# A hybrid decoder layer on eight cores: x tokens issued from the GpSimd queue, other PSUM banks at the FFN borders, first-half copies on two engines, and dilated queries sorted by GpSimd

### Which function is being tuned?

```python
DILATED_PATTERNS = ((128, 1), (512, 4), (2048, 16))   # window, dilation
def dilated_branch(q, k, v, rel_bias, window, dilation):
    # query t attends to t - j*dilation, j = 0..window/dilation
    qs = split(q)                      # residue classes mod dilation
    kk, vv = with_prev(split(k)), with_prev(split(v))
    s = einsum('bhrnqd,bhrnkd->bhrnqk', qs, kk) * Dh ** -0.5 + bias
    ...
def reference(x, mem, ...):
    h = rmsnorm(x, g_mix_pre)
    ...                                # o_fox and o_dil from h @ w_in
    x = x + rmsnorm(merge_heads(concat([o_fox, o_dil])) @ w_out, g_mix_post)
    h, hm = rmsnorm(x, g_xattn_pre), rmsnorm(mem, g_mem)
    x = x + rmsnorm(memory_cross_attention(h, hm, ...), g_xattn_post)
    h = rmsnorm(x, g_ffn_pre)
    y = (silu(h @ w_gate) * (h @ w_up)) @ w_down
    x = x + rmsnorm(y, g_ffn_post)
```

### What does the change do?

1. The x tokens of blocks 1 to 3 are issued from GpSimd's queue, which also stores the outputs: block 1's at the start of the tail, those of a later block right after the stores of the block two before it. SyncE's tail queue then holds only FFN weights. Block 0's x tokens have a semaphore of their own.
2. In blocks 1 to 3 the gate and up tiles 0 and 1 are written to banks 4 to 7 (the front's), tiles 2 and 3 wait for the four norm steps that free banks 0 to 3, and the front waits before its first uses of banks 4 to 7 there.
3. The first down half's four copies out of PSUM are split: VectorE copies tiles 0 and 2, ScalarE 1 and 3.
4. GpSimd copies each round's dilated queries into sorted order: for dilation 16 in all rounds (a new buffer DQ16), for dilation 4 in rounds 1 to 7 (in QS[0], which is idle after slot 8). TensorE's moving reads of these units are then contiguous. The keys stay strided.

```diff
--- before.py
+++ after.py
@@ -196,6 +196,8 @@
         WC8 = [ar.alloc(32, F32).rearrange("p (h t) -> p h t", t=4) for _ in range(2)]
         RW = [ar.alloc(32, F32).rearrange("p (h t) -> p h t", t=4) for _ in range(2)]
         RCF = ar.alloc(8, F32)
+        DQ16 = ar.alloc(CH, BF16)
+        DQ4 = QS[0]
         QX0 = QX[0].rearrange("p h n -> p (h n)").bitcast(F32)
         AG = QX0[:, 0:OC]
         DF = [QX0[:, OC * (i + 1):OC * (i + 2)] for i in range(2)]
@@ -282,9 +284,11 @@
         d_ag, d_df, v_fin, t_to, v_to = sem("d_ag"), [sem(f"d_df{i}") for i in range(2)], sem("v_fin"), sem("t_to"), sem("v_to")
         d_r = [sem(f"d_r{i}") for i in range(8)]
         g_wb = sem("g_wb")
+        p_q16, p_q4 = sem("p_q16"), sem("p_q4")
         d_dk, d_vd, v_b, v_acc, a_ld, a_rd, v_otd = (sem("d_dk"), sem("d_vd"), sem("v_b"), sem("v_acc"), sem("a_ld"),
                                                      sem("a_rd"), sem("v_otd"))
 
+        d_xf = sem("d_xf")
         d_gp, d_wt, d_mem, d_wo, d_wxm = sem("d_gp"), sem("d_wt"), sem("d_mem"), sem("d_wo"), sem("d_wxm")
         d_x2 = [sem(f"d_x2{i}") for i in range(2)]
         d_wc = [sem(f"d_wc{i}") for i in range(NWC)]
@@ -299,7 +303,7 @@
                                                      sem("t_om"), sem("v_rcpm"), sem("v_omt"))
         a_sqf, a_lnf, a_rsf, v_tnf, v_xf, g_out = (sem("a_sqf"), sem("a_lnf"), sem("a_rsf"), sem("v_tnf"),
                                                    sem("v_xf"), sem("g_out"))
-        v_y0, a_sq0, v_ssf = sem("v_y0"), sem("a_sq0"), sem("v_ssf")
+        v_y0, a_y0, a_sq0, v_ssf = sem("v_y0"), sem("a_y0"), sem("a_sq0"), sem("v_ssf")
 
 
 
@@ -555,6 +559,12 @@
         def y_bank(tb, t):
             return YB if tb else 2 * (t % 2)
 
+        def g_bank(tb, j):
+            return PSB[4 + 2 * j] if tb and j < 2 else G_ps2[j % 2]
+
+        def u_bank(tb, j):
+            return PSB[5 + 2 * j] if tb and j < 2 else U_ps2[j % 2]
+
         def wc_gate(tb, j):
             return 88 * tb + 2 * j
 
@@ -658,7 +668,7 @@
                 e.dma_start(out=WXK, in_=Wxk_b.rearrange("(k p) n -> p k n", p=128)).then_inc(d_wxm, 16)
                 e.dma_start(out=WXV, in_=Wxv_b.rearrange("(k p) n -> p k n", p=128)).then_inc(d_wxm, 16)
                 for t in range(4):
-                    e.dma_start(out=X2[0][:, t, :], in_=x_own[128 * t:128 * (t + 1), :]).then_inc(d_x2[0], 16)
+                    e.dma_start(out=X2[0][:, t, :], in_=x_own[128 * t:128 * (t + 1), :]).then_inc(d_xf, 16)
 
             def last_loads():
                 e.wait_ge(t_g, NB)
@@ -731,19 +741,10 @@
                     e.wait_ge(t_wc, c - NWC + 1)
                 e.dma_start(out=WC[c % NWC][:, 0:src.shape[-1]], in_=src).then_inc(d_wc[c % NWC], 16)
 
-            def x_loads(tb):
-                if tb >= 2:
-                    e.wait_ge(g_out, 64 * (tb - 1))
-                for t in range(4):
-                    gt = 4 * tb + t
-                    e.dma_start(out=X2[tb % 2][:, t, :], in_=x_own[128 * gt:128 * (gt + 1), :]).then_inc(d_x2[tb % 2], 16)
-
             for tb in range(4):
                 for j in range(NJ):
                     weights(wc_gate(tb, j), Wg_b[128 * j:128 * (j + 1), :])
                     weights(wc_up(tb, j), Wu_b[128 * j:128 * (j + 1), :])
-                    if j == 2 and tb + 1 < 4:
-                        x_loads(tb + 1)
                 for hh in range(2):
                     for j in range(NJ):
                         weights(wc_down(tb, hh, j), Wd_b[128 * j:128 * (j + 1), 512 * hh:512 * (hh + 1)])
@@ -840,6 +841,10 @@
                 m, i = d // NDIL, d % NDIL
                 if i == 0:
                     e.wait_ge(d_dk, 32 * (m + 1))
+                if i == 4 and m >= 1:
+                    e.wait_ge(p_q4, m)
+                if i == 8:
+                    e.wait_ge(p_q16, m + 1)
                 dd = dil_d(i)
                 for hh in range(2):
                     rows = slice(64 * hh, 64 * hh + 64)
@@ -852,6 +857,9 @@
                         KV = K.rearrange("p (t n r) -> p t r n", t=6, r=4)
                         QV = Q.rearrange("p (t n r) -> p t r n", t=2, r=4)
                         qa, qb, qm = QV[:, 0, i - 4, :], QV[:, 1, i - 4, :], QV[:, :, i - 4, :]
+                        if m >= 1:
+                            c0 = 256 * (i - 4)
+                            qa, qb, qm = DQ4[rows, c0:c0 + 128], DQ4[rows, c0 + 128:c0 + 256], DQ4[rows, c0:c0 + 256]
                         kp, km, kc = KV[:, 3, i - 4, :], KV[:, 4, i - 4, :], KV[:, 5, i - 4, :]
                     else:
                         break
@@ -865,7 +873,7 @@
                             for hh in range(2):
                                 rows = slice(64 * hh, 64 * hh + 64)
                                 KV = DKT[rows, :].rearrange("p (n r) -> p r n", r=16)
-                                QV = DQT[rows, :].rearrange("p (n r) -> p r n", r=16)
+                                QV = DQ16[rows, :].rearrange("p (r n) -> p r n", r=16)
                                 c0 = 512 * hh + 128 * j + 64 * part
                                 mm = e.matmul(S_ps[u % 2][:, c0:c0 + 64], KV[:, r, 64 * part:64 * part + 128], QV[:, r, :],
                                               start=True, stop=True)
@@ -1568,7 +1576,7 @@
                     if u == out0_at(t, "add"):
                         n, Tn = norm0["post", t], Tn2[t % 2]
                         e.wait_ge(d_gp, 32)
-                        e.wait_ge(d_x2[0], 64)
+                        e.wait_ge(d_xf, 64)
                         e.wait_ge(a_rs, n + 1)
                         e.scalar_tensor_tensor(out=Tn, in0=Tn, scalar=SSd4[n % 4][:, 3:4], in1=GPOST[:, 0, :], op0=ALU.mult,
                                                op1=ALU.mult).then_inc(v_tn, 1)
@@ -1741,12 +1749,25 @@
                 e.indirect_dma_start(out=AG, out_offset=None, in_=CAP_s,
                                      in_offset=bass.IndirectOffsetOnAxis(ap=GIDX[:, g:g + 1], axis=0)).then_inc(d_ag, 16)
 
+            def sorted_queries(m):
+                e.wait_ge(d_dk, 32 * (m + 1))
+                if m >= 1:
+                    e.wait_ge(t_qk, max(d_at[NDIL * m - 1] + 1, slot_end[8]))
+                    e.tensor_copy(out=DQ4.rearrange("p (r t n) -> p r t n", r=4, t=2),
+                                  in_=DQT.rearrange("p (t n r) -> p r t n", t=2, r=4)).then_inc(p_q4, 1)
+                e.tensor_copy(out=DQ16.rearrange("p (r n) -> p r n", r=16),
+                              in_=DQT.rearrange("p (n r) -> p r n", r=16)).then_inc(p_q16, 1)
+
+            sorted_at = {slot_start[2]: 0, slot_start[9] + 2: 1}
+            sorted_at.update({dil_end[m - 1] + 4: m for m in range(2, 8)})
             load(0)
             squares(0)
             load(1)
             load(2)
             wait_own(e)
             for u in range(NU):
+                if u in sorted_at:
+                    sorted_queries(sorted_at[u])
                 for k, b, i in items_at.get(u - 1, ()):
                     if k == "St" and b + 1 < NB:
                         squares(b + 1)
@@ -1783,6 +1804,9 @@
                                 n = post_no(tb, "post0", t)
                                 if n >= 1:
                                     e.wait_ge(v_tn, n)
+                                if tb >= 2 and t == 0:
+                                    e.wait_ge(a_sg, NJ * (tb - 1) + 1)
+                                    e.wait_ge(v_at, NJ * (tb - 1) + 1)
                                 gt = 4 * tb + t
                                 for kc in range(8):
                                     mm = e.matmul(PSB[YB + hh], OTall[:, kc, 128 * gt:128 * (gt + 1)],
@@ -1790,6 +1814,9 @@
                                 if hh == 1:
                                     mm.then_inc(t_y, 1)
                         if k == pre1_at(t, "turn"):
+                            if tb >= 2 and t == 0:
+                                e.wait_ge(a_sg, NJ * (tb - 1) + 2)
+                                e.wait_ge(v_at, NJ * (tb - 1) + 2)
                             transposes(pre_no(tb, "pre1", t))
                     if k == query_at("matmul"):
                         e.wait_ge(ht_in, pre_no(tb, "pre1", 3) + 1)
@@ -1840,23 +1867,23 @@
                     J = NJ * tb + j
                     c = wc_gate(tb, j)
                     e.wait_ge(d_wc[c % NWC], 16 * (c // NWC + 1))
-                    if j >= 2:
+                    if tb and 2 <= j < 4:
+                        e.wait_ge(v_tnf, 4 * (tb - 1) + 2 * j - 3)
+                    elif j >= 2:
                         e.wait_ge(a_sg, J - 1)
-                    elif tb >= 1:
-                        e.wait_ge(v_tnf, 4 * (tb - 1) + 2 * j + 1)
                     for kc in range(8):
-                        mm = e.matmul(G_ps2[j % 2], WC[c % NWC][:, 128 * kc:128 * (kc + 1)], HT3[:, kc, :],
+                        mm = e.matmul(g_bank(tb, j), WC[c % NWC][:, 128 * kc:128 * (kc + 1)], HT3[:, kc, :],
```

(47 more changed lines are left out.)

### Where does the old version spend its time?

The page is one execution under the profiler, slowest core; times in us unless marked ns, Lnnn a source line. Parts: engine busy times, 40 slices in busy tenths (PEclk is TensorE's granted clock), DMA queues, the critical chain, the costliest instruction groups (busy, mean ns, idle before and its releaser), DMA issues.

```text
span 2598.3 us, 57137 instructions; the slowest of 8 cores (2565.9 to 2598.3 us)
## 1 busy us (share of the span) xinstructions
PE 2282.5 (88%) x20500; PEld 1163.0 (45%) x20500; DVE 1104.6 (43%) x1543; ACT 1585.7 (61%) x2149; POOL 388.4 (15%) x252
## 2 busy tenths in 40 slices
PE   3999998999999998988889889889759979989896
PEld 1444444555555554554545445445424334334342
DVE  3323431334344345454454554544643443533512
ACT  2321127688888886776867768677776436545411
POOL 3341101221221221112111221110000000000000
PEclk9889989999999998998999989899979989989998
DMA  9862241143345542644413214212213343343453
GB/s 205 185 116 41 62 114 38 46 91 71 72 84 92 96 91 56 124 101 67 94 22 93 69 22 96 41 39 93 87 66 94 106 162 98 107 161 103 138 157 117
DMA packets 180509, 241.62 MB, mean 93 GB/s; under 512 B 47632, under 2 KB 127888, under 8 KB 179344
## 3 DMA queue, kind: packets, MB, share of 16 engines
q1 hardware_dynamic: 107088, 155.62, 19.1%
q0 software_dynamic: 47808, 76.06, 18.0%
q10 hardware_dynamic: 25344, 6.29, 1.1%
HBM read 261.22 MB, written 63.73 MB: 125 GB/s over the span
## 4 chain that ended last, share of the span: by engine, by line
PE 70%; issue 10%; DVE 9%; ACT 8%; DMA 2%; SPq 1%; DVEq 0%; POOL 0%; ACTq 0%; POOLq 0%
PE psall L895 9%; PE psall L994 8%; PE psall L1082 7%; PE psall L1074 7%; PE psall L784 7%; PE psall L1873 5%; PE psall L1848 5%; PE psall L791 5%; PE psall L1859 4%; ACT arena L1187 4%; PE psall L900 2%; PE psall L870 1%; DVE arena L1538 1%; DVE arena L2032 1%; PE psall L1788 1%
## 5 line engine op out<-in xcount | busy, mean ns | idle before, releaser
L1187 ACT ACTIVATE arena<-psall 128x1024 bf16<-128x1024 f32 x960 | 940.6, 1023 | 273.4 <-PE psall L895 269.0
L994 PEld LDWEIGHTS psall<-arena 128*128 128x128 bf16 x8256 | 370.0, 99 | 192.5 <-issue 46.4
L895 PE MATMUL psall<-arena 64*128 64x512 bf16 (+3 forms) x2112 | 381.5, 389 | 53.6 <-ACT arena L1187 38.4
L994 PE MATMUL psall<-arena 128*128 128x65 bf16 x8256 | 407.0, 196 | 10.4 <-issue 4.2
L1074 PE MATMUL psall<-arena 128*128 128x512 bf16 x960 | 291.4, 393 | 36.6 <-DVE arena L1529 26.2
L1082 PE MATMUL psall<-arena 128*128 128x512 bf16 x960 | 286.8, 393 | 6.2 <-DVE arena L1538 5.7
L1724 POOL TENSOR_TENSOR arena<-arena 128x4096 bf16<-128x4096 bf16 x30 | 210.3, 7011 | 215.9 <-PE psall L1009 179.2
L784 PE MATMUL psall<-arena 128*128 128x512 bf16 (+1 forms) x800 | 193.4, 406 | 30.5 <-ACT arena L1108 30.5
L1848 PE MATMUL psall<-arena 128*128 128x512 bf16 x704 | 176.2, 396 | 27.9 <-DMA arena<-Wg_b 15.8
L895 PEld LDWEIGHTS psall<-arena 64*128 64x128 bf16 x2112 | 100.7, 93 | 205.4 <-issue 176.1
L1123 ACT ACTIVATE arena<-psall,arena 128x512 bf16<-128x512 f32 x64 | 43.9, 686 | 231.1 <-PE psall L791 231.1
(11 more groups left out here) (202 smaller groups left out, 2677.5 us busy)
## 6 DMA issues: line engine op xcount, KB each, us to landing
arena<-xT POOLq DMA_DIRECT2D x42, 1024.0 KB, 10.7
arena<-Wg_b SPq DMA_DIRECT2D x88, 256.0 KB, 2.6
arena<-Wu_b SPq DMA_DIRECT2D x88, 256.0 KB, 2.6
arena<-Wd_b SPq DMA_DIRECT2D x176, 128.0 KB, 2.2
CAP_s<-arena SPq DMA_DIRECT2D x56, 260.0 KB, 3.2
arena<-w SPq DMA_DIRECT2D x4, 2048.0 KB, 13.4
arena<-DV_s SPq DMA_DIRECT2D x16, 512.0 KB, 6.8
arena<-x_own SPq DMA_DIRECT2D x16, 512.0 KB, 6.9
```

Source lines behind the costliest of these rows:

```text
L895: mm = e.matmul(S_ps[u % 2][:, 512 * hh + c0:512 * (hh + 1)], KX[s % 2][rows, hp, 128 * kt:128 * (kt + 1)], q, start=True, stop=(s >= 2))
L994: mm = e.matmul(O_ps[:, 512 * hh + 65 * t:512 * hh + 65 * (t + 1)], PT[n % 4][:, 512 * hh + 128 * t:512 * hh + 128 * (t + 1)], VX[s % 2][: ...
L1187: e.activation(out=PT[n % 4], in_=S_ps[u % 2], func=AF.Exp).then_inc(a_exp, 1)
```

### How long did it take before?

| what | us |
|---|---|
| median of 3 runs | 2597.12 (2586.31, 2597.12, 2704.92) |
| the profiled execution: its own time, its span | 2599.82, 2598.3 |
| spans of the eight cores | 2565.9 to 2598.3 |
| TensorE busy / ScalarE / VectorE / GpSimd | 2282.5 / 1585.7 / 1104.6 / 388.4 |
| TensorE's share of the chain that ended last | 70% |
| FFN weights' matmuls, first start to last start of the gate tiles | 1954.1 to 2535.1 |
| median landing time of an x_own load / of a gate weight load | 6.9 / 2.6 |

### What happened to the run time?

New time over old: 0.9846, so faster.

| | us |
|---|---|
| before, median | 2589.3 |
| after, median | 2550.62 |
| ratio, with its 95% interval | 0.9846 (0.9816 to 0.9877) |
| profiled execution after: its own time, its span | 2549.42, 2547.6 |
| spans of the eight cores after | 2528.7 to 2547.6 |

The ratio is a gain of 40 us in 2589 (32 to 48); 34 us were forecast. Some executions of this eight-core program run at a lower granted clock on one die or both and take 3 to 7% longer, whatever the kernel; the ratio is of the others.

A forecast was written before the change was run, and what follows sets the result against it. TensorE was taken to bound the kernel in both touched stages, so only its waits and slow matmuls could give time: 25 us in the tail plus 9 us in the dilated units, 2597 - 34 = 2563 us, range 2540 to 2588.

The forecast's parts named there:

- the tail: FFN stage with the front beside it: queue, banks and split copies together were to give 25 us.
- the dilated units: Sweep: contiguous queries of dilations 16 and 4, less the cost of GpSimd's copies, were to give 9 us.
- The queue: Tail borders: moving x loads to GpSimd removes 15.8 us of weight waits and 5 us of slow matmuls; net 13 us.
- 8 us come back: Two tail borders: x tokens still start after the stores and VectorE waits in order, returning 4 us per border.
- The banks: Tail: the front's banks remove most of TensorE's 10.7 us wait for norm steps over four stands, giving 9 us.
- The split copies: Tail: splitting the copies halves a wait of 6.6 us, giving 3 us.
- The sorted queries: Sweep's dilated units: contiguous queries save at most 6 us in dilation 16 and about 5 us in dilation 4.
- its bound: Dilation 16: weight loads with strided keys take 31.7 of TensorE's 37.7 us busy, so at most 6 us can go.
- GpSimd's copies: Sweep: 15 copies run beside slack, but beside VectorE too, and take 1 to 2 us back.
- The slower case: Sweep and borders: GpSimd's work costs more than queries save, and x tokens block VectorE as long as weights did; about 2610 us.
- The feared delay of GpSimd's squares and value fills: Sweep, each of eight rounds: GpSimd's waits and strided copies delay them; part of the case of about 2610 us.

### Why was the prediction right, and where a term was off?

**The time and its sum.** 34 us were forecast and the ratio gives 40 (32 to 48). The forecast put 25 us in the tail and 9 in the dilated units. In the traces (medians of the eight cores) the FFN stage, from the first gate matmul to the last down matmul, went from 625.7 to 601.4 us, and the sweep, from the last projection of the own tokens to its last value matmul, from 1545.4 to 1529.4. Four kernels that share the changed FFN stage took 601.4 to 605.0 us for it, and four that share the changed sweep 1526.7 to 1529.4, so 21 to 24 and 16 to 19 us. The forecast was right for the tail and about half of what came for the dilated units, and single terms were off in both.

**The main cause.** The change takes away waits of TensorE in the FFN stage (21 to 24 us) and shortens its matmuls on strided queries in the sweep (16 to 19 us). The largest single parts are the sort and the queue: with the queries read in place again, and nothing else undone, the sweep took 1544.8 us, 15 to 18 more, and with the x loads alone back behind SyncE's weights the FFN stage took 615.0 us, 10 to 14 more.

**The queue: right.** The prediction said that two waits of TensorE for gate weights (15.8 us) and the slow clock behind them (5 us) go, and that 8 us come back since the x tokens still start only after the stores and VectorE waits for them in order. Net 13 us were forecast; with the loads back behind the weights the FFN stage took 615.0 us, 12 more than the mean of 603.2 us of the kernels with the move. With the x loads of blocks 2 and 3 left out altogether the two stretches that wait for them, each from a block's last down matmul to the next block's first, took 111.9 and 111.4 us instead of 116.4 and 115.8 in the mean of the kernels with the loads, so their landing costs 9 us where 8 were allowed. Not all of VectorE's idle time comes back at TensorE: VectorE waits 24.0 us for x tokens before its product of gate and up, and TensorE stands 6.7 us for VectorE's norm before the front's output projection. The first group of eight matmuls after a stand takes 3.57 us, before and after the change, where one in full stride takes 1.89; the granted clock was 0.50 behind such a stand of 3.4 us, which is 1.2 GHz, and 1.00 (2.4 GHz) 8 us later.

**The banks: the size about right by luck, the places not.** 9 us were forecast as most of the 10.7 us of waiting for the norm steps, spread over the borders. With the banks alone undone the FFN stage took 610.8 us, 6 to 9 more. But 6.0 us of it come at the last border, where no front (the output projection, norms and cross-attention of the next block) runs beside the FFN. That is more than the gap of 3.5 us there between the last down and the first gate matmul: before, the first gate and up groups behind the gap took 2.62 and 2.65 us instead of 1.89, and short waits for the norm steps followed, which the prediction left out (L1848 gate, L1859 up tiles):

```profile
...
2457.73 2.62 PE L1848 MATMUL psall<-arena 128*128 128x512 bf16 x8 [3.53 <-DVE arena L2109]
2460.58 2.65 PE L1859 MATMUL psall<-arena 128*128 128x512 bf16 x8 [0.23 <-DVE arena L2109]
2463.43 1.89 PE L1848 MATMUL psall<-arena 128*128 128x512 bf16 x8 [0.20 <-DVE arena L2109]
2466.27 1.89 PE L1859 MATMUL psall<-arena 128*128 128x512 bf16 x8 [0.96 <-DVE arena L2109]
...
```

At the other two borders the gap of 3.5 us went too, and a new stand of 3.6 us came before the front's first matmuls, which need bank 4 back from VectorE's first product; VectorE makes that product only after all four norm steps. That stand is the step that the prediction did not see. With the x loads on SyncE, the new banks gave 0.3 and 0.4 us at these two borders, and with them on GpSimd about 2 and 1. There the wait was moved, not removed.

**The split copies: forecast too small.** 3 us were forecast from half of a wait of 6.6 us. The wait fell to 4.3 us, but the down stretches of the four blocks (first to last down matmul) became 1.0, 2.0, 1.5 and 1.0 us shorter, 5.5 in all. They kept their new lengths, 48.9, 48.9, 49.3 and 39.5 us, in each kernel in which the x loads, the banks or the queries alone were put back, so of the four parts only the split is left as their source. No run put back the split itself, and why it gives more than its wait is open. By these runs the queue gave 12 us, the banks 8 (610.8 against the mean of 603.2) and the split 5.5: 25 in all, against 21 to 24 measured for the stage.

**The sorted queries: the cause right, its bound wrong.** The prediction took the busy time of dilation 16's weight loads, 31.7 us, as a floor for its matmuls' 37.7 us, and allowed 6 us. That step failed: the matmuls came down to 21.1 us and the busy time of the loads to 20.1. With only dilation 16 sorted the sweep took 1533.4 us, 11.4 less than with all queries in place (1544.8). The weight loads run beside the matmuls and overlap each other, so the time that they cover followed the pace of the matmuls, which the reads of the moving data had set: 512 matmuls in 37.7 us before and in 21.1 after. A single load took no less than before, 146 ns in the mean and then 159, and still their busy time fell by a third, because they lie closer over each other. The keys that they load were strided in both kernels. So the busy time of the loads was no floor for the matmuls. Here is the pair, before and after, with the shortest, median and longest duration in ns:

```profile
...
L870 PEld LDWEIGHTS psall<-arena x512: 137/145/178, 1027.0 to 1777.6; 64*128 64x128 bf16 x171
L870 PE MATMUL psall<-arena x512: 279/304/334, 1027.2 to 1777.8; 64*128 64x64 bf16 x171
...
```

```profile
...
L878 PEld LDWEIGHTS psall<-arena x512: 137/162/178, 1016.3 to 1748.5; 64*128 64x128 bf16 x171
L878 PE MATMUL psall<-arena x512: 188/223/258, 1016.5 to 1748.5; 64*128 64x64 bf16 x171
...
```

The read of a dilation-16 query steps 32 bytes from one element to the next; contiguous, a matmul of 64 columns took 223 ns instead of 304. The Trainium skill, in "Advanced Engine Details and Errata", section "SBUF Cachelines", states that SBUF has lines of 16 bytes, that two accesses in one line are needed to absorb the latency, and that an access on a new line each time is penalised. By that rule step 32 should be slow, and the trace agrees. By the same rule a step of 8 bytes, dilation 4, should read at full rate, since two bf16 elements lie in each line. There the measurement differs and decides: the eight matmuls of 256 columns of one round's dilation-4 units took 406 ns before and 269 after.

```profile
...
L859 PE MATMUL psall<-arena x8: 404/406/408, 1108.4 to 1127.9; 64*128 64x256 bf16 x8
...
```

```profile
...
L867 PE MATMUL psall<-arena x8: 269/269/269, 1097.3 to 1117.4; 64*128 64x256 bf16 x8
...
```

Sorting dilation 4 beside dilation 16 took 4 to 7 us off the sweep, where 5 were forecast.

**GpSimd's copies: small, not free.** 1 to 2 us were allowed. A copy takes 1.11 us for dilation 4 and 2.06 for dilation 16, 24.3 us of GpSimd over the 15 of them. With contiguous reads and no copies at all, the sweep took 1523.8 us against 1526.7 to 1529.4 in the four kernels that have them: 3 to 6 us, from one execution. One way is seen in the trace: some instructions of VectorE that work on SBUF alone take longer beside a copy. One of 128x32 elements took 2.41 us there and 0.19 elsewhere, and VectorE was busy 708 to 709 us in the sweep with the copies and 704 without. How much of the 3 to 6 us goes this way was not isolated. The feared delay of GpSimd's squares and value fills did not show: no wait of TensorE for them is among its longest.

**The other side of the forecast.** The slower case, about 2610 us, needed both the copies to cost more than they save and the x tokens to hold the borders up through VectorE for as long as the weights had. Neither came: the copies cost 3 to 6 us against 21 us saved (1544.8 to 1523.8, reads contiguous and no copies), and the x tokens 9 us at the two borders, against 20 us with the x loads behind the weights (121.2 and 121.6 us, and without the late loads 111.9 and 111.4).

### What carries over to other kernels?

A queue is a chain too: where one load waits for a store, everything issued behind it waits, and moving the waiting load to the queue that does the store frees the rest, but the waiting load's own consumer has to be priced as well, here at nearly half of what the move removed (9 of 20 us). When a border wait is removed by lending a neighbour's buffers, look for who needs those buffers next; the gain was full only at the border where nobody did. For a matmul with strided operands, price the moving side by a contiguous matmul of the same shape, and not by the busy time of the weight loads that run beside it. A copy that runs beside slack of its own engine is to be priced at its neighbours too, here at VectorE.

### What was not expected of the hardware?

- Both operands of dilation 16 are strided, and only the moving one was repaired: the matmul of 64 columns fell from 304 to 223 ns, while a load of strided weights took 146 ns in the mean before and 159 after, against 93 ns for contiguous ones of the same shape (L895 of the kernel before).
- A step of 8 bytes in bf16 moving data costs as well: 406 against 269 ns for 256 columns.
- A VectorE instruction on 128x32 elements in SBUF took 2.41 us beside a GpSimd copy of 2.03 us and ended with it, where it takes 0.19 us alone; one of 128x512 that reads PSUM took its usual 0.69 us beside a copy.
- The untouched own stage took 350 us on one die and 369 on the other in the kernel before, and 352 to 359 on all cores in the changed one: the spans of a single pair of profiles would have booked up to 17 us of that to the change, which is why the stages were compared one by one.
